# Sparse attention: probabilities copied by SyncE's transfers into float32r buffers and transposed there, one step later

## The chip, the cores and the metric

The kernel runs on one core of one Trainium2 chip. Five engines work side by side, each with its own queue of instructions: TensorE (PE: matmuls and transposes; its loads of the stationary operand are listed as PEld), VectorE (DVE), ScalarE (ACT), GpSimd (POOL) and SyncE (SP), which here issues nearly all transfers. They wait for one another through semaphores. The metric is the device time of one execution in microseconds.

## The reference

Two blocks run one after the other on 256 tokens of width 1024, all in float32: first a band attention, an MLP, a gated recurrence and another MLP; then a block that mixes three branches (gated linear attention, a sparse attention, a cross attention). The change is in the sparse attention, with 8 heads of width 128 and 2 key/value heads:

```python
def dsa_mixer(q, k, v, iq, ik, iw, z, rel_bias):
    ...
        _, idx = lax.top_k(score, topk)            # topk = 64 of 256 keys
        ...
        logits = jnp.einsum('bqcgd,bqncd->bqcgn', qb, k_sel)
        logits = logits + bias                     # relative positions
        logits = jnp.where(valid, logits, -1e30)
        p = jax.nn.softmax(logits, axis=-1)
        o = jnp.einsum('bqcgn,bqncd->bqcgd', p, v_sel)
    return o * jax.nn.silu(z)
```

The kernel does not gather keys: it adds a mask to the logits of all visible keys, so that each head's probabilities are a 256 x 256 lower triangle of blocks of 128, three blocks side by side in 384 columns.

## The kernel before, in words

**Weights.** 1 MB tiles of 128 x 2048 float32 go through a ring of five raw buffers (`RAW`), in the order of one list (`PLAN`). SyncE's `load(u)` waits until TensorE has finished tile u - 5 and then issues the transfer. ScalarE cuts each half tile to float32r (`hi`, L822, at most three tiles kept), VectorE subtracts (`lo`, L1349). A product with the weights is made of three float32r terms: high times high, high times low, low times high. In `half` (L329) the first two are one matmul of 512 columns (L338) and the third one of 256 (L346); `tokens` (L412) makes three matmuls of 512 through `mm3` (L293 to L295). The results of `half` leave in two parts: ScalarE copies the second half of the bank to `bt` (L853), VectorE adds the first (L1363, L1365).

**The sparse-attention loop** (L669 to L688 on TensorE, L1171 to L1186 on ScalarE, L1772 to L1800 on VectorE). It comes directly behind the four `dz` tiles (L665), whose results ScalarE passes through Silu in two pieces (L1169); after the second, the tables for exp and log are loaded again (`preload_act_table_set`, L1170). Each step i of ten takes its projection work from the list `DSA_STEPS`: two halves of `dq` tile 3 in step 0, two of `xq` tile 0 in step 1, one half of `xq` in steps 2 to 7, the two token halves of `gz` tile 0 in steps 8 and 9. Behind that work TensorE does for the heads: the scores of head i (L460, L461), the transposes of the probabilities of head i - 1 (L468), the weighted values of head i - 2 (L473, L474). Between scores and transposes VectorE adds the bias and takes the row maximum (L1787), ScalarE does exp (L907), VectorE divides by the sum (L1419, L1422, semaphore `p_made`). ScalarE copies the three transposed blocks from bank 5 to `PT` (L912). The probabilities lie in two buffers `L[0]`, `L[1]` by turns; VectorE's L1787 of head n waits until the transposes of head n - 2 have read its buffer. GpSimd makes the bias (L2032). After the loop come the rest of `gz` and a stage that needs the gated outputs of all eight heads (`d_low`, L724), with ScalarE's L1199 at its beginning.

**Formats.** The scores, transposes and weighted values are plain float32 matmuls; a float32 matmul shows as two instructions in the trace, a transpose as one. A float32r operand has to come out of an operation that writes float32r, or out of a transfer that copies words.

Of the kernel before, what the change touches and what calls it, by code (L numbers as in the profile page):

```python
# [8 lines left out]
P = 128  # L9
# [3 lines left out]
F32 = mybir.dt.float32  # L13
# [54 lines left out]
ROWS_ADDED = {"wo": 0, "w2_0": 4, "rout": 8, "w2_1": 12}  # L68
ATTN_TILES = [(name, i) for i in range(1, 4) for name in ("wk", "wq")] + [("wo", i) for i in range(3)]
DSA_STEPS = [[("dq", 3, 0), ("dq", 3, 1)], [("xq", 0, 0), ("xq", 0, 1)]]  # L70
DSA_STEPS += [[("xq", i, j)] for i in range(1, 4) for j in range(2)] + [[("gz", 0, 0)], [("gz", 0, 1)]]
INDEX_STEPS = [("dk", 0), ("dk", 1), ("dq", 0), ("dq", 1)]
CROSS_STEPS = [[("xz", 1, 0)], [("xz", 1, 1)], [("xz", 2, 0), ("xz", 2, 1)], [("xz", 3, 0), ("xz", 3, 1)],
               [("tg", 0, 0)], [("tg", 0, 1)]]
# [16 lines left out]
def build(nc, A, out):  # L91
    ctx = ExitStack()

    def sem(name):
        return ctx.enter_context(nc.semaphore(name))
# [11 lines left out]
    toep_in, toep2_in, toep_cut = [sem(f"toep_in{i}") for i in range(4)], sem("toep2_in"), sem("toep_cut")  # L107
    first_in, warm_set, kq_scaled, q_scaled, mk_scaled, tok_made = (
        [sem(f"first_in{i}") for i in range(5)], sem("warm_set"), sem("kq_scaled"), sem("q_scaled"), sem("mk_scaled"), sem("tok_made"))
    eps_set, v_step, a_step = sem("eps_set"), sem("v_step"), sem("a_step")  # L110
    x_high, x_low = sem("x_high"), sem("x_low")
    sq_made, sq_added, rstd_made = sem("sq_made"), sem("sq_added"), sem("rstd_made")
# [40 lines left out]
    def slot(name, i, free=(NC, S), dt=F32, off=0):  # L153
        return place(name, o_slot[i] + off, free, dt)

    def small(name, free, dt=F32):
        n = 4
        for f in free:
            n *= f
        return place(name, region((n + 31) // 32 * 32), free, dt)  # L160

    vec = small("vec", [NV])
    ones = small("ones", [P])
    ident = small("ident", [P])
    gmask = small("gmask", [P])
    o_sq = region(4 * 1024)
    o_tmp = region(5 * 1024)
# [49 lines left out]
    merged = slot("merged", 5, [2, D])  # L217
    ik, low = slot("ik", 5, [S]), slot("low", 5, [S], off=1024)
    sc, wk_, cm = [slot(f"sc{n}", 5, [384], off=2048 + 1536 * n) for n in range(3)]
    rl = [slot(f"rl{n}", 10, [384], off=1536 * n) for n in range(2)]  # L220
    iw, mx8 = slot("iw", 10, [2, 32], off=3072), slot("mx8", 10, [2, 8], off=3328)
    up = slot("up", 10, [P], off=4096)
# [48 lines left out]
    def pe():  # L271
# [192 lines left out]
        def turn(n, blocks, b=5):  # L464
            p.wait_ge(p_made, n + 1)
            done = fill(("turn", n), b)
            for src, dst in blocks:
                m = PE.transpose(bank[b][:, dst:dst + P], L[n % 2][:, src:src + P], ident[:, :])  # L468
            m.then_inc(done, 1)

        def weigh(n, o, V, a, b):
            p.wait_ge(*free["turn", n])
            PE.matmul(o, V[:, 0, a:b], PT[n % 2][:, 0:256], start=True, stop=False)  # L473
            return PE.matmul(o[:, P:S], V[:, 1, a:b], PT[n % 2][:, 256:384], start=False, stop=True)  # L474
# [191 lines left out]
            cols("dz", i, X2, (0, 1) if i % 2 else (4, 5))  # L666

        p.wait_ge(*free["dv", 1])
        for i in range(10):  # L669
            for name, a, b in DSA_STEPS[i]:  # L670
                if name == "gz":
                    tokens("gz", a, X, (6, 3), (b,))
                else:
                    half(name, a, b, X2, (6, 3)[b])
            if i < 8:
                p.wait_ge(*free["dq", i])
                p.wait_ge(*free["dk", i // 4])
                scores(dq[:, i, :], dk[:, i // 4, :], 4, ("s", 16 + i))
            if 1 <= i < 8:
                turn(16 + i - 1, CAUSAL)  # L680
            if i >= 2:
                n = i - 2
                c = (n // 4) * 128
                p.wait_ge(*free["turn", 16 + n])
                done = fill(("dav", n), 7)
                weigh(16 + n, bank[7][:, 0:S], dv, c, c + 128).then_inc(done, 1)
            if i == 8:
                turn(16 + i - 1, CAUSAL)  # L688
        tokens("gz", 1, X, (6, 3))
        for i in range(2, 4):  # L690
            tokens("gz", i, X, (2, 7))

# [109 lines left out]
    def act():  # L802
# [365 lines left out]
                a.wait_ge(*free["dz", 2 * i + 1])  # L1168
                ACTE.activation(sz[:, 2 * i - 2:2 * i + 2, :], sz[:, 2 * i - 2:2 * i + 2, :], ACT.Silu).then_inc(silu_made, 1)  # L1169
        ACTE.preload_act_table_set(LOGS)  # L1170
        for i in range(10):  # L1171
            for name, t, j in DSA_STEPS[i]:
                at_half(name, t, j)
                if name != "gz":
                    second(name, 2 * t + j, scale={"dq": 128 ** -0.5, "xq": 1.0 / 16}[name])
            if 1 <= i <= 8:
                n = i - 1
                a.wait_ge(*full[("av", 7) if n < 2 else ("dav", n - 2)])
                turned(16 + n, 384)
            if i < 8:  # L1180
                a.wait_ge(*free["s", 16 + i])
                soft(16 + i, TT)
            n = i - 2
            if n >= 0:
                a.wait_ge(*free["dav", n])
                ACTE.activation(yh[:, n, :], tmp[n % 2][:, :], ACT.Copy).then_inc(d_high, 1)  # L1186
# [145 lines left out]
    def dve():  # L1332
# [436 lines left out]
            d.wait_ge(d_high, n + 1)  # L1769
            DVE.tensor_tensor(yl[:, n, :], tmp[n % 2][:, :], yh[:, n, :].bitcast(F32), ALU.subtract).then_inc(d_low, 1)  # L1770

        for i in range(10):  # L1772
            for name, t, j in DSA_STEPS[i]:
                at_half(name, t, j)
                if name == "dq":
                    joined(dq[:, 2 * t + j, :], "dq", 2 * t + j, scale=128 ** -0.5)
                elif name == "xq":
                    d.wait_ge(*full["s", 16 + 2 * t + j])
                    joined(xq[:, 2 * t + j, :], "xq", 2 * t + j, scale=1.0 / 16)
            if i < 8:  # L1780
                n = 16 + i
                Lb, s_ = L[n % 2], stat[:, n % 16, :]
                d.wait_ge(*full["s", n])
                d.wait_ge(both_made, i + 1)
                d.wait_ge(*full["turn", n - 2])
                for m, (c, e) in enumerate(TT):
                    x = DVE.tensor_tensor_reduce(out=Lb[:, c:e], in0=bank[4][:, c:e], in1=both[n % 2][:, c:e], scale=-1.0,  # L1787
                                                 scalar=3.4e38, op0=ALU.add, op1=ALU.min, accum_out=s_[:, m:m + 1])
                x.then_inc(freed[4], 1)
            n = i - 2  # L1790
            if n >= 0:
                if n:
                    d_split(n - 1)
                d.wait_ge(*full["dav", n])
                d.wait_ge(silu_made, n // 4 + 1)
                if n >= 2:
                    d.wait_ge(d_low, n - 1)
                DVE.tensor_tensor(tmp[n % 2][:, :], bank[7][:, 0:S], sz[:, n, :], ALU.mult).then_inc(freed[7], 1)
            if i < 8:
                soft(16 + i, TT)  # L1800
# [84 lines left out]
        for i in range(6):  # L1885
            for name, t, j in CROSS_STEPS[i]:
                at_half(name, t, j)
                if name == "xz":
                    to_zx(2 * t + j)
            if i < 4:  # L1890
                n = 24 + i
                Lb, s_ = L[n % 2], stat[:, n % 16, :]
                d.wait_ge(*full["s", n])
                d.wait_ge(*full["turn", n - 2])
                DVE.tensor_scalar(Lb[:, :], bank[4][:, :], -1.0, None, ALU.mult).then_inc(freed[4], 1)
                d.wait_ge(*free["s", n])
                DVE.tensor_reduce(s_[:, 0:2], Lb[:, :].rearrange("p (a b) -> p a b", a=2), AX, ALU.min).then_inc(cross_min, 1)
                if i:
                    pt_lows(i - 1)
                soft(n, [(0, 256), (256, 512)])  # L1900
                r = slice(i * 256, i * 256 + 256)
                d.wait_ge(mv_high, i + 1)
                DVE.tensor_tensor(mvl[:, :, r], mv[:, :, r], mvh[:, :, r].bitcast(F32), ALU.subtract).then_inc(mv_low, 1)
            if i < 2:
                xq_lows(2 + i)
            if i == 4:
                pt_lows(3)
            if 1 <= i <= 4:
                g_gated(i - 1)
            if i >= 3:  # L1910
                gla_low(i - 3)
# [123 lines left out]
    def sp():  # L2035
# [19 lines left out]
        load(3)  # L2055
        load(4)
        SP.dma_start(mem[:, :, :], A["memT"]).then_inc(mem_in, 16)
        for u_ in range(5, TILES):
            load(u_)
            if 5 <= u_ < 9:  # L2060
                i = u_ - 5
                SP.dma_start(T[:, 4 * i:4 * i + 4, :], A["T"][:, 4 * i:4 * i + 4, :]).then_inc(toep_in[i], 16)
            if u_ == T_OF["wo", 0]:
                SP.dma_start(h[:, :, :], A["x"].rearrange("(s p) d -> p s d", p=P)).then_inc(h_in, 16)
            if u_ == T_OF["w1_0", 8]:
                SP.dma_start(bo[:, :], bass.AP(A["bo"].tensor, 0, [[0, P], [1, D]])).then_inc(bo_in, 16)
            if u_ == T_OF["w1_1", 8]:
                SP.dma_start(gF[:, :], bass.AP(A["gF"].tensor, 0, [[0, P], [1, D]])).then_inc(gf_in, 16)
            if u_ == T_OF["wf", 0]:
                s.wait_ge(ox_gated, 4)  # L2070
                SP.dma_start(gP[:, :], bass.AP(A["gP"].tensor, 0, [[0, P], [1, D]])).then_inc(gp_in, 16)
# [98 lines left out]
```

## Time and profile before

| | |
|---|---|
| time, three runs | 977.11 us median (975.89, 977.11, 977.18) |
| profiled execution | span 975.9 us, 13399 instructions |
| TensorE busy | 968.3 us, 99% of the span |
| VectorE, ScalarE, GpSimd busy | 680.5, 588.6, 66.2 us |
| mean granted clock of TensorE | 0.999 of full speed (2.4 GHz) |
| transfers | 180.33 MB, mean 185 GB/s |

The span runs from the first to the last instruction of the one execution that the profiler recorded; its own time is not listed apart from it. Busy is the time in which at least one instruction of an engine is under way. Matmuls overlap in their pipeline, so their cost is read from the distance between starts, not from the duration of one.

### The profile page before, as it was taken

The numbers are of one execution on the slowest core, as the hardware profiler recorded it, in microseconds if no ns is written. First come the engines' busy times: TensorE is split into PE (matmuls) and PEld (weight loads), VectorE is DVE, ScalarE is ACT, GpSimd is POOL, SyncE is SP. The second block draws the span as 40 slices with busy tenths as digits, with TensorE's granted clock in tenths as the row PEclk, the third lists the DMA queues.
The fourth block names the chain that finished last, engine by engine and source line by source line (L and its number), as shares of the span: only waits on it lengthen the run. The fifth ranks groups of instructions, "written<-read, shape, count | busy, mean of one in ns | idle before, by whom it ended". The sixth has DMA issues, their size and how long they took to land.

```text
span 975.9 us, 13399 instructions
## 1 busy us (share of the span) xinstructions
PE 968.3 (99%) x5146; PEld 826.0 (85%) x5146; DVE 680.5 (70%) x1161; ACT 588.6 (60%) x1042; POOL 66.2 (7%) x80
## 2 busy tenths in 40 slices
PE   8999999999999999999999999999999999999997
PEld 6887788888888898888888888888888888988886
DVE  5877786666568789666665588778767554877564
ACT  6777755454457897645454467547876555684443
POOL 1322110000000242000000000000011000000000
PEclk9999999999999999999999999999999999999999
DMA  9753545655455445555655556445543544335551
GB/s 368 296 194 134 184 173 186 224 176 211 174 196 185 146 165 192 182 187 184 226 178 207 177 198 250 173 175 188 198 165 105 193 148 170 132 133 209 177 189 44
DMA packets 27119, 180.33 MB, mean 185 GB/s; under 512 B 2992, under 2 KB 3888, under 8 KB 6320
## 3 DMA queue, kind: packets, MB, share of 16 engines
q1 hardware_dynamic: 26336, 176.98, 50.7%
q0 software_dynamic: 288, 2.10, 0.6%
q8 instruction: 41, 0.67, 0.3%
q10 hardware_dynamic: 432, 0.39, 0.1%
q14 instruction: 22, 0.18, 0.0%
HBM read 178.41 MB, written 1.05 MB: 184 GB/s over the span
## 4 chain that ended last, share of the span: by engine, by line
PE 99%; DMA 1%; DVE 0%; ACT 0%; SPq 0%; issue 0%; DVEq 0%
PE bank L338 25%; PE bank L293 16%; PE bank L295 16%; PE bank L294 16%; PE bank L346 13%; PE bank L308 1%; PE bank L468 1%; PE bank L484 1%; PE bank L589 1%; PE bank L518 1%; PE bank L309 1%; DMA front<-in_front 1%; PE bank L529 1%; PE bank L404 0%; PE bank L399 0%; PE bank L400 0%
## 5 line engine op out<-in xcount | busy, mean ns | idle before, releaser
L1349 DVE TENSOR_TENSOR lo<-raw,hi 128x1024 fp32r<-128x1024 f32 x318 | 375.9, 1229 | 20.1 <-ACT hi L822 19.9
L822 ACT ACTIVATE hi<-raw 128x1024 fp32r<-128x1024 f32 x318 | 320.3, 1050 | 100.1 <-PE bank L295 98.2
L338 PE MATMUL bank<-X,hi 128*128 128x512 f32 x1016 | 266.3, 394 | 0.0
L338 PEld LDWEIGHTS bank<-X,hi 128*128 128x128 f32 x1016 | 185.0, 189 | 32.8
L346 PEld LDWEIGHTS bank<-X,lo 128*128 128x128 f32 x1016 | 138.5, 190 | 10.1
L346 PE MATMUL bank<-X,lo 128*128 128x256 f32 x1016 | 141.6, 282 | 0.0
L853 ACT ACTIVATE bt<-bank 128x256 f32<-128x256 f32 x135 | 51.0, 380 | 141.5 <-PE bank L338 133.1
L1363 DVE TENSOR_TENSOR zr<-bank,bt 128x256 f32<-128x256 f32 x64 | 27.2, 424 | 108.9 <-ACT bt L853 108.9
L293 PE MATMUL bank<-hi,zh 128*128 128x512 f32 x256 | 100.0, 390 | 0.0
L295 PE MATMUL bank<-hi,zl 128*128 128x512 f32 x256 | 99.8, 390 | 0.0
L294 PE MATMUL bank<-lo,zh 128*128 128x512 f32 x256 | 99.6, 389 | 0.0
L293 PE MATMUL bank<-hi,X 128*128 128x512 f32 (+1 forms) x176 | 67.9, 386 | 0.0
L295 PE MATMUL bank<-hi,X 128*128 128x512 f32 (+1 forms) x176 | 66.9, 380 | 0.0
L294 PE MATMUL bank<-lo,X 128*128 128x512 f32 (+1 forms) x176 | 66.8, 380 | 0.0
L295 PEld LDWEIGHTS bank<-hi,zl 128*128 128x128 f32 x256 | 48.1, 188 | 10.4
L294 PEld LDWEIGHTS bank<-lo,zh 128*128 128x128 f32 x256 | 48.1, 188 | 10.2
L293 PEld LDWEIGHTS bank<-hi,zh 128*128 128x128 f32 x256 | 48.2, 188 | 8.8
L997 ACT ACTIVATE zh<-zf 128x256 fp32r<-128x256 f32 x64 | 26.6, 416 | 21.3 <-DVE zf L1520 21.3
L295 PEld LDWEIGHTS bank<-hi,X 128*128 128x128 f32 x176 | 33.1, 188 | 6.4
L293 PEld LDWEIGHTS bank<-hi,X 128*128 128x128 f32 x176 | 33.1, 188 | 6.2 <-issue 0.3
L294 PEld LDWEIGHTS bank<-lo,X 128*128 128x128 f32 x176 | 33.1, 188 | 6.0
L907 ACT ACTIVATE L<-L,stat 128x256 f32<-128x256 f32 (+1 forms) x56 | 25.5, 457 | 20.4 <-DVE stat L1482 9.8
(345 smaller groups left out, 1420.5 us busy)
## 6 DMA issues: line engine op xcount, KB each, us to landing
raw<-in_w SPq DMA_DIRECT2D x64, 1024.0 KB, 4.7
raw<-in_rin SPq DMA_DIRECT2D x8, 1024.0 KB, 4.8
raw<-in_wk SPq DMA_DIRECT2D x4, 1024.0 KB, 10.3
raw<-in_wq SPq DMA_DIRECT2D x4, 1024.0 KB, 8.3
raw<-in_wo SPq DMA_DIRECT2D x4, 1024.0 KB, 4.7
raw<-in_mk SPq DMA_DIRECT2D x4, 1024.0 KB, 4.8
raw<-in_mv SPq DMA_DIRECT2D x4, 1024.0 KB, 4.8
raw<-in_rout SPq DMA_DIRECT2D x4, 1024.0 KB, 4.6
```

The lines of the kernel that those rows point to most:

```text
L293: PE.matmul(o, ah, bh, start=start, stop=False)
L294: PE.matmul(o, ah, bl, start=False, stop=False)
L295: return PE.matmul(o, al, bh, start=False, stop=stop)
L308: PE.matmul(bank[b][:, :], wh[:, c:c + P], both_, start=k_ == 0, stop=False, skip_group_check=True)
L338: return PE.matmul(bank[b][:, :], wh[:, c:c + P], x[:, k_, :, :].rearrange("p a b -> p (a b)"), start=k_ == 0, stop=k_ == NC - 1, skip_gro ...
L346: PE.matmul(bank[b][:, 0:S], wl[:, c:c + P], x[:, k_, 0, :], start=False, stop=False, skip_group_check=True)
L822: ACTE.activation(hi[u_ % HIS][:, c], raw[u_ % RAW][:, c], ACT.Copy).then_inc(hi_cut, 1)
L853: ACTE.activation(bt[n % BT][:, :], bank_of[key][:, S:2 * S], func, scale=scale, **kw).then_inc(bt_made, 1)
L907: i = ACTE.activation(Lb[:, c:e], Lb[:, c:e], ACT.Exp, scale=-1.0, bias=s_[:, m:m + 1], accum_out=s_[:, 2 + m:3 + m])
L997: ACTE.activation(zh[i % 3][:, j, :], zf[c % 4][:, :], ACT.Copy).then_inc(z_high, 1)
L1349: DVE.tensor_tensor(lo[u_ % RAW][:, c], raw[u_ % RAW][:, c], hi[u_ % HIS][:, c].bitcast(F32), ALU.subtract).then_inc(lo_cut, 1)
L1363: DVE.tensor_tensor(dst, first, rest, ALU.add).then_inc(free[key][0], 1)
```

## The change

- A float32r identity `turner` is made by ScalarE with a copy of `ident`, after the reload of the tables that follows the `dz` tiles. TensorE waits for it (`turner_made`) before the loop.
- SyncE issues a transfer for each head (`move`), which copies the 384 words per row of `L` into one of two float32r buffers `Lt`, when the probabilities are made. The list `MOVES` says ahead of which weight load each stands. VectorE's L1787 waits for these copies, in place of the transposes, before it overwrites `L`.
- TensorE transposes from `Lt` with `turner` in float32r (`turn_moved`), two steps after the scores instead of one; the weighted values follow three steps after the scores. The loop has eleven steps; the new last one takes the first token half of `gz` tile 1, which came right behind the loop.
- The two waits in the cross attention are widened, so that its logits don't overwrite `L` before the last copies.

```diff
--- before.py
+++ after.py
@@ -68,7 +68,9 @@
 ROWS_ADDED = {"wo": 0, "w2_0": 4, "rout": 8, "w2_1": 12}
 ATTN_TILES = [(name, i) for i in range(1, 4) for name in ("wk", "wq")] + [("wo", i) for i in range(3)]
 DSA_STEPS = [[("dq", 3, 0), ("dq", 3, 1)], [("xq", 0, 0), ("xq", 0, 1)]]
-DSA_STEPS += [[("xq", i, j)] for i in range(1, 4) for j in range(2)] + [[("gz", 0, 0)], [("gz", 0, 1)]]
+DSA_STEPS += [[("xq", i, j)] for i in range(1, 4) for j in range(2)] + [[("gz", 0, 0)], [("gz", 0, 1)], [("gz", 1, 0)]]
+MOVES = {T_OF["xq", 0] + RAW: [0], T_OF["xq", 1] + RAW: [1, 2], T_OF["xq", 2] + RAW: [3, 4], T_OF["xq", 3] + RAW: [5, 6],
+         T_OF["gz", 0] + RAW: [7]}
 INDEX_STEPS = [("dk", 0), ("dk", 1), ("dq", 0), ("dq", 1)]
 CROSS_STEPS = [[("xz", 1, 0)], [("xz", 1, 1)], [("xz", 2, 0), ("xz", 2, 1)], [("xz", 3, 0), ("xz", 3, 1)],
                [("tg", 0, 0)], [("tg", 0, 1)]]
@@ -107,6 +109,7 @@
     toep_in, toep2_in, toep_cut = [sem(f"toep_in{i}") for i in range(4)], sem("toep2_in"), sem("toep_cut")
     first_in, warm_set, kq_scaled, q_scaled, mk_scaled, tok_made = (
         [sem(f"first_in{i}") for i in range(5)], sem("warm_set"), sem("kq_scaled"), sem("q_scaled"), sem("mk_scaled"), sem("tok_made"))
+    turner_made, p_moved = sem("turner_made"), [sem(f"p_moved{i}") for i in range(2)]
     eps_set, v_step, a_step = sem("eps_set"), sem("v_step"), sem("a_step")
     x_high, x_low = sem("x_high"), sem("x_low")
     sq_made, sq_added, rstd_made = sem("sq_made"), sem("sq_added"), sem("rstd_made")
@@ -162,6 +165,7 @@
     vec = small("vec", [NV])
     ones = small("ones", [P])
     ident = small("ident", [P])
+    turner = small("turner", [P], F32R)
     gmask = small("gmask", [P])
     o_sq = region(4 * 1024)
     o_tmp = region(5 * 1024)
@@ -217,6 +221,7 @@
     merged = slot("merged", 5, [2, D])
     ik, low = slot("ik", 5, [S]), slot("low", 5, [S], off=1024)
     sc, wk_, cm = [slot(f"sc{n}", 5, [384], off=2048 + 1536 * n) for n in range(3)]
+    Lt = [slot(f"Lt{n}", 5, [384], F32R, off=3584 + 1536 * n) for n in range(2)]
     rl = [slot(f"rl{n}", 10, [384], off=1536 * n) for n in range(2)]
     iw, mx8 = slot("iw", 10, [2, 32], off=3072), slot("mx8", 10, [2, 8], off=3328)
     up = slot("up", 10, [P], off=4096)
@@ -468,6 +473,14 @@
                 m = PE.transpose(bank[b][:, dst:dst + P], L[n % 2][:, src:src + P], ident[:, :])
             m.then_inc(done, 1)
 
+        def turn_moved(i):
+
+            p.wait_ge(p_moved[i % 2], 16 * (i // 2 + 1))
+            done = fill(("turn", 16 + i), 5)
+            for src, dst in CAUSAL:
+                m = PE.transpose(bank[5][:, dst:dst + P].bitcast(F32R), Lt[i % 2][:, src:src + P], turner[:, :])
+            m.then_inc(done, 1)
+
         def weigh(n, o, V, a, b):
             p.wait_ge(*free["turn", n])
             PE.matmul(o, V[:, 0, a:b], PT[n % 2][:, 0:256], start=True, stop=False)
@@ -666,7 +679,8 @@
             cols("dz", i, X2, (0, 1) if i % 2 else (4, 5))
 
         p.wait_ge(*free["dv", 1])
-        for i in range(10):
+        p.wait_ge(turner_made, 1)
+        for i in range(11):
             for name, a, b in DSA_STEPS[i]:
                 if name == "gz":
                     tokens("gz", a, X, (6, 3), (b,))
@@ -676,17 +690,15 @@
                 p.wait_ge(*free["dq", i])
                 p.wait_ge(*free["dk", i // 4])
                 scores(dq[:, i, :], dk[:, i // 4, :], 4, ("s", 16 + i))
-            if 1 <= i < 8:
-                turn(16 + i - 1, CAUSAL)
-            if i >= 2:
-                n = i - 2
+            if 2 <= i < 10:
+                turn_moved(i - 2)
+            if i >= 3:
+                n = i - 3
                 c = (n // 4) * 128
                 p.wait_ge(*free["turn", 16 + n])
                 done = fill(("dav", n), 7)
                 weigh(16 + n, bank[7][:, 0:S], dv, c, c + 128).then_inc(done, 1)
-            if i == 8:
-                turn(16 + i - 1, CAUSAL)
-        tokens("gz", 1, X, (6, 3))
+        tokens("gz", 1, X, (6, 3), (1,))
         for i in range(2, 4):
             tokens("gz", i, X, (2, 7))
 
@@ -1168,19 +1180,20 @@
                 a.wait_ge(*free["dz", 2 * i + 1])
                 ACTE.activation(sz[:, 2 * i - 2:2 * i + 2, :], sz[:, 2 * i - 2:2 * i + 2, :], ACT.Silu).then_inc(silu_made, 1)
         ACTE.preload_act_table_set(LOGS)
-        for i in range(10):
+        ACTE.activation(turner[:, :], ident[:, :], ACT.Copy).then_inc(turner_made, 1)
+        for i in range(11):
             for name, t, j in DSA_STEPS[i]:
                 at_half(name, t, j)
                 if name != "gz":
                     second(name, 2 * t + j, scale={"dq": 128 ** -0.5, "xq": 1.0 / 16}[name])
-            if 1 <= i <= 8:
-                n = i - 1
+            if 2 <= i <= 9:
+                n = i - 2
                 a.wait_ge(*full[("av", 7) if n < 2 else ("dav", n - 2)])
                 turned(16 + n, 384)
             if i < 8:
                 a.wait_ge(*free["s", 16 + i])
                 soft(16 + i, TT)
-            n = i - 2
+            n = i - 3
             if n >= 0:
                 a.wait_ge(*free["dav", n])
                 ACTE.activation(yh[:, n, :], tmp[n % 2][:, :], ACT.Copy).then_inc(d_high, 1)
@@ -1769,7 +1782,7 @@
             d.wait_ge(d_high, n + 1)
             DVE.tensor_tensor(yl[:, n, :], tmp[n % 2][:, :], yh[:, n, :].bitcast(F32), ALU.subtract).then_inc(d_low, 1)
 
-        for i in range(10):
+        for i in range(11):
             for name, t, j in DSA_STEPS[i]:
                 at_half(name, t, j)
                 if name == "dq":
@@ -1782,12 +1795,15 @@
                 Lb, s_ = L[n % 2], stat[:, n % 16, :]
                 d.wait_ge(*full["s", n])
                 d.wait_ge(both_made, i + 1)
-                d.wait_ge(*full["turn", n - 2])
+                if i < 2:
+                    d.wait_ge(*full["turn", n - 2])
+                else:
+                    d.wait_ge(p_moved[i % 2], 16 * (i // 2))
                 for m, (c, e) in enumerate(TT):
                     x = DVE.tensor_tensor_reduce(out=Lb[:, c:e], in0=bank[4][:, c:e], in1=both[n % 2][:, c:e], scale=-1.0,
                                                  scalar=3.4e38, op0=ALU.add, op1=ALU.min, accum_out=s_[:, m:m + 1])
                 x.then_inc(freed[4], 1)
-            n = i - 2
+            n = i - 3
             if n >= 0:
                 if n:
                     d_split(n - 1)
@@ -1891,6 +1907,7 @@
                 n = 24 + i
                 Lb, s_ = L[n % 2], stat[:, n % 16, :]
                 d.wait_ge(*full["s", n])
+                d.wait_ge(p_moved[n % 2], 16 * 4)
                 d.wait_ge(*full["turn", n - 2])
                 DVE.tensor_scalar(Lb[:, :], bank[4][:, :], -1.0, None, ALU.mult).then_inc(freed[4], 1)
                 d.wait_ge(*free["s", n])
@@ -2055,7 +2072,16 @@
         load(3)
         load(4)
         SP.dma_start(mem[:, :, :], A["memT"]).then_inc(mem_in, 16)
+        def move(i):
+            n = 16 + i
+            if i >= 2:
+                s.wait_ge(*full["turn", n - 2])
+            s.wait_ge(p_made, n + 1)
+            SP.dma_start(Lt[i % 2][:, :].bitcast(F32), L[n % 2][:, 0:384]).then_inc(p_moved[i % 2], 16)
+
         for u_ in range(5, TILES):
+            for i in MOVES.get(u_, ()):
+                move(i)
             load(u_)
             if 5 <= u_ < 9:
                 i = u_ - 5
```

## Rows read from the trace of the kernel before

**Rows 1.** The page: busy times, and the chain that ended last, by engine.

```profile
PE 968.3 (99%) x5146; PEld 826.0 (85%) x5146; DVE 680.5 (70%) x1161; ACT 588.6 (60%) x1042; POOL 66.2 (7%) x80
...
PE 99%; DMA 1%; DVE 0%; ACT 0%; SPq 0%; issue 0%; DVEq 0%
```

**Rows 2.** TensorE's waits, whole program: total us, times, longest us.

```profile
PE bank L496 <- POOL warm L1995: 1.3, 1, 1.3
PE bank L378 <- ACT hi L920: 1.1, 1, 1.1
```

**Rows 3.** Timeline of TensorE in the loop: start, us, instruction, xcount.

```profile
724.08 0.38 PE L461 MATMUL bank<-dk,dq 128*128 128x128 f32 x2
724.30 0.49 PE L468 MATMUL bank<-ident,L 128*128 128x128 f32 x3
724.62 0.60 PE L473 MATMUL bank<-PT,dv 128*128 128x256 f32 x2
725.06 0.38 PE L474 MATMUL bank<-PT,dv 128*128 128x128 f32 x2
...
728.51 0.39 PE L461 MATMUL bank<-dk,dq 128*128 128x128 f32 x2
...
753.95 0.59 PE L473 MATMUL bank<-PT,dv 128*128 128x256 f32 x2
```

**Rows 4.** Timeline of TensorE, from the last half of dz into dq.

```profile
707.79 2.00 PE L338 MATMUL bank<-X,hi 128*128 128x512 f32 x8
...
712.43 1.12 PE L346 MATMUL bank<-X,lo 128*128 128x256 f32 x8
```

**Rows 5.** Groups of TensorE's loads by form: busy us, mean ns of one.

```profile
L468 PEld LDWEIGHTS bank<-ident,L 128*128 128x128 f32 x88 | 10.3, 140 | 1.9 <-issue 0.2
...
L529 PEld LDWEIGHTS bank<-PT,v 128*64 128x64 f32 x64 | 3.9, 136 | 3.6 <-issue 2.5
...
L460 PEld LDWEIGHTS bank<-dk,dq 128*128 128x128 f32 x16 | 3.0, 190 | 0.3
```

**Rows 6.** Timeline of all engines, from the last dz result into the loop.

```profile
708.22 0.38 ACT L853 ACTIVATE bt<-bank 128x256 f32<-128x256 f32 x1 [2.41 <-PE bank L338]
708.64 0.42 DVE L1363 TENSOR_TENSOR sz<-bank,bt 128x256 f32<-128x256 f32 x1 [2.37 <-ACT bt L853]
...
709.10 1.06 ACT L1169 ACTIVATE sz<-sz 128x1024 f32<-128x1024 f32 x1 [0.49 <-DVE sz L1363]
...
710.18 1.28 ACT L1170 ACT_TABLE_LOAD   x1
...
711.47 1.06 ACT L822 ACTIVATE hi<-raw 128x1024 fp32r<-128x1024 f32 x1
```

**Rows 7.** Groups of ScalarE by form: two small operations, mean ns of one.

```profile
L1186 ACT ACTIVATE yh<-tmp 128x256 fp32r<-128x256 f32 x8 | 3.2, 404 | 2.1 <-DVE tmp L1798 2.1
...
L1151 ACT ACTIVATE sq<-gb 128x128 f32<-128x128 f32 x4 | 1.2, 294 | 0.0
```

**Rows 8.** Timeline at the start of the kernel, where TensorE waits for ScalarE.

```profile
8.57 1.14 ACT L920 ACTIVATE hi<-front 128x512 fp32r<-128x512 f32 x2
...
9.24 0.73 PE L378 MATMUL bank<-hi,X 128*128 128x512 f32 x2 [1.14 <-ACT hi L920]
...
9.81 0.62 PE L381 MATMUL bank<-hi,X 128*128 128x512 f32 x2
```

**Rows 9.** Timeline of one head: scores, weight load issued, probabilities made.

```profile
719.87 0.59 PE L460 MATMUL bank<-dk,dq 128*128 128x256 f32 x2
720.06 0.33 SPq L2043 DMA_DIRECT2D raw<-in_gz  x1
...
722.95 0.55 DVE L1422 TENSOR_SCALAR L<-L,stat 128x256 f32<-128x256 f32 x2
```

**Rows 10.** Transfers by issue: KB each, median us from issue to landing.

```profile
raw<-in_gz SPq DMA_DIRECT2D x4, 1024.0 KB, 4.7
...
out<-res SPq DMA_DIRECT2D x4, 256.0 KB, 2.0
...
sc<-in_cm ACTq DMA_DIRECT2D x1, 192.0 KB, 5.3
```

**Rows 11.** Line L1199 alone: xcount, durations ns (min/median/max), first and last start us.

```profile
L1199 ACT ACTIVATE at<-bank x4: 277/278/278, 771.8 to 810.6; 128x128 f32<-128x128 f32 x4
```

**Rows 12.** Timeline at the start of the kernel: TensorE's warm-up matmuls.

```profile
1.33 3.78 PE L496 MATMUL bank<-warm 128*128 128x512 f32 x4 [1.33 <-POOL warm L1995]
```

## The prediction

> **What bounds the kernel now.** I read the page first, and in it the busy times and the chain that ended last [rows 1]. TensorE is busy 968.3 of 975.9 us, and 99% of the chain is its own matmuls. Then the list of TensorE's waits [rows 2]: two entries in the whole program, 1.3 and 1.1 us, both in its first ten microseconds. So nothing hides TensorE anywhere in the region of the change: an instruction that gets shorter there is won in full, and any wait that is put into TensorE's queue is lost in full, unless whatever it waits for is already done. The third view is TensorE's timeline through the sparse-attention loop [rows 3]. One step has a period of 4.43 us (724.08 to 728.51 between the same pair of score matmuls): half a weight tile, the scores, three transposes, the weighted values.
>
> **The transposes.** 24 of them (eight heads, three blocks) change from float32 to float32r. The next instruction starts 0.32 us after the first of three [rows 3] (724.30 to 724.62), so one takes 107 ns, and the eight heads together 8 x 0.32 = 2.6 us. This is all that the changed format could possibly return. No float32r matmul of 128 columns stands in the trace. From below, the float32r streams give a price [rows 4]: eight of 512 columns in 2.00 us, last one about 0.39, make (2.00 - 0.39) / 7 = 230 ns each; eight of 256 in 1.12, last one 0.28, make 120 ns. Carried on to 128 columns that is 120 - 110 / 2 = 65 ns, a gain of 24 x 42 = 1.0 us. From above, a float32 matmul of 128 columns is two passes of 107 ns [rows 3] (724.08 to 724.30, two instructions); if float32r at this short size falls back to that, a transpose costs 0.22 us, a loss of 24 x 0.11 = 2.6 us. Between them lies no gain, if the loading of the stationary operand sets the pace: a load of 64 columns is recorded at 136 ns and one of 128 at 190 [rows 5], so 64 columns more cost 54 ns and 128 about 107. I take 65 ns, because the transposes' own loads are recorded at 140 ns [rows 5], as short as the 64-column ones, and so do not look like the limit. Term: -1.0 us, bounds -1.0 and +2.6.
>
> The Trainium skill, "TensorE: Matmul & The Clock Gate", section "LDWEIGHTS (loading the stationary operand)", states a load time that goes with columns alone, columns / 1.2 in ns, an estimate of 107 ns for 128. The pair of load rows agrees with it, the transposes' load row does not. By that rule the transposes would gain nothing, and the sum below would be +3.9 instead of +2.9 us.
>
> **The transposing matrix, and the wait for it.** This is the largest term. ScalarE makes the float32r identity `turner` with one new copy, and TensorE gets a wait for it ahead of the loop, that is ahead of the first half of the `dq` tile 3 and not ahead of the first transpose two steps later. Everything that follows is queued behind that wait. So I ask when ScalarE gets there. The copy stands behind the second Silu and the reload of the exponential tables. In the trace [rows 6]: the last `dz` half leaves its bank with the 0.38 us ScalarE copy at 708.22; VectorE adds the two parts at 708.64, 0.42 us; Silu runs from 709.10, 1.06 us; the table load from 710.18, 1.28 us, to 711.46. The new copy then starts where the weight cut L822 starts now, at 711.47. Its price is that of a 128x128 ScalarE operation, 294 ns [rows 7] (the 128x256 copy to float32r beside it takes 404), so it ends at 711.76. TensorE starts the `dq` half at present at 707.79 + 0.23 = 708.02: the eight matmuls of the row at 707.79 are the last of `dz` and seven of `dq` [rows 4]. Nothing that ScalarE and VectorE do in this chain can be earlier, since it begins with the end of the very `dz` matmuls that TensorE has just run. For the restart I have one row: at the start of the kernel ScalarE's operation ends at 8.57 + 0.62 = 9.19, TensorE begins at 9.24, and its first two matmuls take 0.73 us where a steady pair takes 0.62 [rows 8]; 0.05 us of signal and 0.11 of a load that nothing covers. So TensorE goes on at 711.92 instead of 708.02. Term: +3.9 us, bounds 3.5 (copy nearly free, load covered) and 4.1 (copy at 0.40).
>
> **The copies.** Eight copies of 192 KB on SyncE's queue. For the probabilities of one head: scores start at 719.87, the scaling on VectorE ends at 722.95 + 0.55 = 723.50, 3.6 us later [rows 9]. The transposes now come two steps after the scores, 2 x 4.43 + 0.65 = 9.5 us after their start, which leaves 5.9 us for a copy. No copy inside the chip's buffer is in the trace; the nearest rows are 2.0 us (256 KB out) and 5.3 us (192 KB in) [rows 10]. Either fits. Every second copy goes out while a weight tile is still landing: that tile is issued at 720.06 [rows 9], takes 4.7 us [rows 10], and ends at 724.8; a copy that has to queue behind it lands 2.0 us later, 6.9 us after its scores, with 2.6 to spare; at 5.3 us it would be 0.7 late. I take nothing, with four heads x 0.7 = 2.8 us as the upper bound. VectorE's new wait on the same copies, in front of the next logits of that buffer and of all that follows in its step, falls at the same time and has the same slack. SyncE's weight loads stand behind the copies in its order. The one directly behind an even copy waits for the end of the half tile before the next scores anyway, 4.43 us after the scores, and the copy is released at 3.6: it holds up nothing, and 0.33 us to issue it fits too [rows 9].
>
> **The shifted step.** The loop grows from ten steps to eleven by taking half of a `gz` tile that followed it: no matmul is added. The order of scores, transposes and weighted values inside a step stays, each transpose merely belongs to the head before. The last head's weighted values come one half tile, some 2.8 us, later; the stage that needs them begins at about 771 us [rows 11], some 17 us after the present last ones at 753.95 [rows 3]. That slack covers it.
>
> **Sum.** +3.9 - 1.0 = +2.9 us. The profiled execution spans 975.9 us, and the lowest of the three times shown is 975.89, so hardly anything lies around the span; the median, 977.11, is 1.2 above. Against the span this is 978.8, against the median 980.0, and 980.0 is the forecast: 0.30% slower. About 0.2%, 2 us, is what a measurement of this kernel can tell from no change.
>
> **The rivals.**
> *The clock falls in the gap.* TensorE would stand still for 3.9 us. The longest idle times that the trace has, 1.3 and 1.1 us [rows 2], say nothing of one this long; after the second the matmuls go on at the 230 ns of full speed [rows 8] (from 9.81, two in 0.62). The price of the lower level is to be read at the start: four warm-up instructions of 512 columns take 3.78 us [rows 12], where two passes of 256 cost 0.44 [rows 3] (724.62 to 725.06), so four of 512 should be 1.7 us; 2.1 us are lost in such a stretch. That gives 982.1. The same page of the Trainium skill, Part 1, says that TensorE's clock halves after idle time, from 2.4 to 1.2 GHz, and comes back after sustained work. No row has such a gap, so I give this a chance of 0.18.
>
> *Float32r at 128 columns is dearer.* +2.6 instead of -1.0: 983.6. For it: the kernel's other float32r matmuls are all of 256 or 512 columns, so no row speaks against it. Against: the straight line through the two sizes. Chance 0.15.
>
> *The copies come late.* Four heads by 0.7 us, 982.8. For: copies behind a weight tile in one queue; against: 2.6 us of slack at the price of the 2.0 us row. Chance 0.06.
>
> *Not slower: the wait is (nearly) met.* One place, the wait ahead of the loop. If the copy of the identity is done by the time TensorE arrives, only the transposes are left: 976.1, no difference that can be told. It decides from a stall of 2.9 us downward, which after the gain of 1.0 leaves less than 2 us: ScalarE would have to be through by 710.8, ahead of the end of its table load. For it only that ScalarE's records show the table load as a separate instruction, whose place could differ; against it the chain of four dependent operations in rows 6. Chance 0.08.
>
> The forecast itself, clock held and transposes between 65 and 107 ns, has 0.53: 979.6 to 981.2. The range goes from 978.8, the smaller stall with the full gain less some tenths of scatter, to 983.8, the dear transposes. Slower by over 0.2% holds in all but the last rival and the low edge of the forecast: 0.88; same 0.11; faster 0.01, as all transposes together are worth 2.6 us and only at no cost at all would they get there.
>
> **What the profile after would show.** TensorE's waits get a new entry of 3.7 to 3.9 us, on the first `dq` half, released by the new ScalarE copy; before and after it the timeline has no gap. Three transposes take 0.20 us instead of 0.32. No wait for a DMA appears on TensorE in the loop. The page's granted clock stays at full level in the slice around 708 us. Wrong would be: no gap at 708 us, a gap at each head's transposes, or transposes of 0.32 us and more.

## The result and the profile after

The changed kernel takes 982.66 us (median of 5 executions, 981.95 to 983.49), the kernel before 977.18 (5 executions, 975.89 to 977.89). The ratio is 1.0056, with an interval of 1.0044 to 1.0068: slower by 5.5 us. The forecast was 980.0 in a range of 978.8 to 983.8. The range held the time and the direction was right; the likeliest case was not the one that came, a rival was.

The page after, its busy times and the chain by engine (answering to [rows 1]):

```profile
span 981.4 us, 13414 instructions
...
PE 970.7 (99%) x5146; PEld 827.5 (84%) x5146; DVE 680.3 (69%) x1161; ACT 589.1 (60%) x1043; POOL 66.1 (7%) x80
...
PE 98%; DMA 1%; ACT 0%; DVE 0%; issue 0%; SPq 0%; DVEq 0%
```

TensorE has the same 5146 matmuls and is busy for 2.4 us longer; the other 3.1 us of the longer span are more idle time. Its waits (answering to [rows 2]; total us, times, longest us) name one of 3.6 us that was not there, while the one at L383 (the former L378) is 0.5 us shorter:

```profile
PE bank L343 <- ACT turner L1183: 3.6, 1, 3.6
PE bank L509 <- POOL warm L2012: 1.3, 1, 1.3
PE bank L383 <- ACT hi L932: 0.6, 1, 0.6
```

The timeline of all engines at that place (answering to [rows 6]; L1183 is the new copy, L343 the former L338):

```profile
708.21 0.39 PE L343 MATMUL bank<-X,hi 128*128 128x512 f32 x1
...
708.64 0.38 ACT L865 ACTIVATE bt<-bank 128x256 f32<-128x256 f32 x1 [2.40 <-PE bank L343]
709.06 0.42 DVE L1376 TENSOR_TENSOR sz<-bank,bt 128x256 f32<-128x256 f32 x1 [2.36 <-ACT bt L865]
...
709.52 1.06 ACT L1181 ACTIVATE sz<-sz 128x1024 f32<-128x1024 f32 x1 [0.49 <-DVE sz L1376]
710.59 1.28 ACT L1182 ACT_TABLE_LOAD   x1
711.88 0.31 ACT L1183 ACTIVATE turner<-ident 128x128 fp32r<-128x128 f32 x1
...
712.25 0.96 PE L343 MATMUL bank<-X,hi 128*128 128x512 f32 x3 [3.64 <-ACT turner L1183]
```

From the last `dz` matmul to the first of `dq` it is 708.21 to 712.25, 4.04 us, where 0.23 is the usual distance: 3.8 us lost. Then come the two `dq` halves, on TensorE's timeline up to the first scores:

```profile
712.25 2.15 PE L343 MATMUL bank<-X,hi 128*128 128x512 f32 x7 [3.64 <-ACT turner L1183]
714.20 1.91 PE L351 MATMUL bank<-X,lo 128*128 128x256 f32 x8
715.91 2.57 PE L343 MATMUL bank<-X,hi 128*128 128x512 f32 x8
718.31 1.12 PE L351 MATMUL bank<-X,lo 128*128 128x256 f32 x8
719.27 0.40 PE L343 MATMUL bank<-X,hi 128*128 128x512 f32 x1
719.51 0.60 PE L465 MATMUL bank<-dk,dq 128*128 128x256 f32 x2
```

Eight matmuls of 256 columns take 1.91 us and then again 1.12; those of 512, 2.57 and elsewhere 2.00. From the first of them to the scores it is 719.51 - 712.25 = 7.26 us, before 713.61 - 708.02 = 5.59: another 1.7 us. The scores that end the 5.59 us, on TensorE's timeline before:

```profile
713.61 0.59 PE L460 MATMUL bank<-dk,dq 128*128 128x256 f32 x2
```

The busy times by stretch say what it is. The columns are the stretch, its length, the busy time (and instructions) of PE, PEld, DVE, ACT and POOL, then the granted clock (1.00 is 2.4 GHz, 0.50 is 1.2), the DMA share and GB/s:

```profile
708.00:712.00 4.00, 0.60 (x5) 0.29 (x3) 1.56 (x2) 2.84 (x4) 0.00 (x0) 1.00 0.54 190
712.00:716.00 4.00, 3.75 (x16) 3.36 (x17) 0.00 (x0) 1.14 (x2) 0.00 (x0) 0.71 0.17 72
716.00:720.00 4.00, 4.00 (x21) 3.42 (x21) 1.56 (x2) 1.62 (x3) 0.00 (x0) 0.86 0.02 4
720.00:740.00 20.00, 20.00 (x121) 17.83 (x120) 14.53 (x46) 13.08 (x35) 5.43 (x9) 1.00 0.56 197
```

The clock went to its lower level behind the gap and came back while TensorE worked on. It did not fall at once, as a shorter stretch shows:

```profile
712.00:714.00 2.00, 1.75 (x7) 1.46 (x8) 0.00 (x0) 1.14 (x2) 0.00 (x0) 0.92 0.34 143
```

A mean of 0.92 over 2 us leaves 0.3 us at the lower level. If the clock stayed there once it had fallen, it fell at about 713.7, by this estimate 1.4 us after TensorE had begun again at 712.25. The page's second part shows it as 9 in every slice of 24 us; a stretch of a few us is needed to see it. At the later steps of the loop, TensorE's timeline (answering to [rows 3]):

```profile
737.74 0.38 PE L466 MATMUL bank<-dk,dq 128*128 128x128 f32 x2
737.88 0.45 PE L481 MATMUL bank<-turner,Lt 128*128 128x128 f32 x3
738.17 0.66 PE L486 MATMUL bank<-PT,dv 128*128 128x256 f32 x2
738.67 0.38 PE L487 MATMUL bank<-PT,dv 128*128 128x128 f32 x2
...
742.12 0.38 PE L466 MATMUL bank<-dk,dq 128*128 128x128 f32 x2
```

A step has 742.12 - 737.74 = 4.38 us instead of 4.43. Eight heads save 0.4 us. Behind the loop, the next stage begins at 776.48 instead of 770.98, 5.5 us later, and nothing changes after that. The two timelines there, after and before:

```profile
776.48 0.60 PE L709 MATMUL bank<-gq,kd 128*128 128x128 f32 x4
```

```profile
770.98 0.60 PE L697 MATMUL bank<-gq,kd 128*128 128x128 f32 x4
```

The balance is 3.8 + 1.7 - 0.4 = 5.1, and 0.4 us by which this execution was already behind ahead of the loop (the same matmul at 708.21, not 707.79). It was so from the start, where the change does nothing: the second matmuls at L390 begin at 10.65 us, those of the kernel before (L385) at 10.27.

### The profile page after: what moved, and what is told of

It is laid out like the page before. It is cut to its first block, busy times and chain, and to the rows that moved or that the text cites. A ratio compares the mean times of both kernels' runs of the same rounds, so it can differ in the third digit from the quotient of the medians.

```text
span 981.4 us, 13414 instructions
## 1 busy us (share of the span) xinstructions
PE 970.7 (99%) x5146; PEld 827.5 (84%) x5146; DVE 680.3 (69%) x1161; ACT 589.1 (60%) x1043; POOL 66.1 (7%) x80
## 4 chain that ended last, share of the span: by engine, by line
PE 98%; DMA 1%; ACT 0%; DVE 0%; issue 0%; SPq 0%; DVEq 0%
PE bank L343 25%; PE bank L298 16%; PE bank L300 16%; PE bank L299 16%; PE bank L351 13%; PE bank L313 1%; PE bank L497 1%; PE bank L473 1%; PE bank L602 1%; DMA front<-in_front 1%; PE bank L531 1%; PE bank L314 1%; PE bank L542 1%; PE bank L486 0%; PE bank L409 0%; PE bank L404 0%
## 5 line engine op out<-in xcount | busy, mean ns | idle before, releaser
L343 PE MATMUL bank<-X,hi 128*128 128x512 f32 x1016 | 267.3, 395 | 3.6 <-ACT turner L1183 3.6
L343 PEld LDWEIGHTS bank<-X,hi 128*128 128x128 f32 x1016 | 185.6, 189 | 36.8 <-ACT turner L1183 4.0
```

The lines of the kernel that those rows point to most:

```text
L343: return PE.matmul(bank[b][:, :], wh[:, c:c + P], x[:, k_, :, :].rearrange("p a b -> p (a b)"), start=k_ == 0, stop=k_ == NC - 1, skip_gro ...
```

## The experiments

Four theories stand against one another: the whole loss is the gap at the wait plus the lower clock behind it; part of it comes from the copies on SyncE or the shifted step; the clock falls for another reason than the gap; the float32r transposes are dearer than thought.

**The wait moved to its use.** TensorE's wait for the identity, put ahead of the first transposes:

```diff
         p.wait_ge(*free["dv", 1])
-        p.wait_ge(turner_made, 1)
         for i in range(11):
...
             if 2 <= i < 10:
+                p.wait_ge(turner_made, 1)
                 turn_moved(i - 2)
```

> The changed kernel with TensorE's wait for the float32r identity moved from ahead of the loop to ahead of the first transposes, two steps later. Theory (the whole loss is the gap at the wait, 3.8 us, and the half-speed clock behind it, 1.7 us; the transposes give back 0.4 us; the copies cost nothing): no wait of TensorE on the identity's copy, granted clock at full level around 712 us, 976.8 us, ratio 0.9996. Rival (part of the loss comes from the copies or from the shifted step): 978 us or more, with waits of TensorE or gaps inside the loop.

Measured: 976.85 us, ratio 0.9995 (0.9986 to 1.0004). TensorE's waits and the stretch behind the former gap, in that kernel's profile:

```profile
PE bank L509 <- POOL warm L2012: 1.3, 1, 1.3
PE bank L383 <- ACT hi L932: 0.5, 1, 0.5
...
712.00:716.00 4.00, 4.00 (x25) 3.52 (x24) 2.44 (x7) 2.71 (x6) 0.46 (x1) 1.00 0.34 104
```

One moved line takes away all 5.5 us, and the clock stays up. The copies, the shifted step and float32r together cost nothing that can be told. This is also the best version of the change, and it is the same as the kernel before within the measurement.

**The wait alone.** The kernel before with the identity's copy and the wait, and nothing else of the change (the declarations of `turner` and of its semaphore are left out here):

```diff
         ACTE.preload_act_table_set(LOGS)
+        ACTE.activation(turner[:, :], ident[:, :], ACT.Copy).then_inc(turner_made, 1)
         for i in range(10):
...
         p.wait_ge(*free["dv", 1])
+        p.wait_ge(turner_made, 1)
         for i in range(10):
```

> The kernel before, with only the float32r identity's copy on ScalarE and TensorE's wait for it ahead of the loop added; transposes, order and transfers are those of before. Theory: 977.2 + 3.8 + 1.7 = 982.7 us, a gap of 3.6 to 3.9 us and some 5 us at a lower granted clock behind it. Rival (the clock falls for another reason than the gap, such as the new transfers): 981.0 us, with the clock at full level.

Measured: 982.67 us, ratio 1.0057 (1.0044 to 1.0069), the whole loss with neither transfers nor float32r transposes. Its five executions take 980.96, 982.67, 983.28, 982.63 and 984.19 us at mean granted clocks of 1.0, 0.997, 0.995, 0.998 and 0.996. The first is the profiled one, and it kept the clock. (The mean counts what lies behind TensorE's last matmul too, 0.68 from 974 to 976 us in the kernel before, so the time tells two executions apart better than the mean.) Its wait, and the first `dq` matmuls behind it:

```profile
PE bank L340 <- ACT turner L1174: 3.6, 1, 3.6
...
711.66 1.90 PE L340 MATMUL bank<-X,hi 128*128 128x512 f32 x7 [3.64 <-ACT turner L1174]
713.40 1.12 PE L348 MATMUL bank<-X,lo 128*128 128x256 f32 x8
...
717.39 0.59 PE L462 MATMUL bank<-dk,dq 128*128 128x256 f32 x2
```

The same idle 3.64 us, and the matmuls at full speed: this execution shows the gap's price alone, 980.96 - 977.2 = 3.8 us. So the two prices are separate, and the clock does not fall in every execution. To the scores it takes 717.39 - 711.66 = 5.73 us here, not 5.59: of the 1.7 us above, 0.1 belongs to the restart, and some 1.5 to the clock. What decides whether it falls in an execution is not shown; the length of the wait alone does not, as 3.64 us came out both ways.

**A shorter gap.** The copy between the second Silu and the table load:

```diff
                 ACTE.activation(sz[:, 2 * i - 2:2 * i + 2, :], sz[:, 2 * i - 2:2 * i + 2, :], ACT.Silu).then_inc(silu_made, 1)
+        ACTE.activation(turner[:, :], ident[:, :], ACT.Copy).then_inc(turner_made, 1)
         ACTE.preload_act_table_set(LOGS)
-        ACTE.activation(turner[:, :], ident[:, :], ACT.Copy).then_inc(turner_made, 1)
```

> The changed kernel with the identity's copy on ScalarE between the second Silu and the reload of the tables, so that TensorE's gap shrinks by the 1.28 us of the reload, to about 2.5 us. Theory A (the clock falls at a gap of this length too): 977.2 - 0.4 + 2.6 + 1.7 = 981.1 us. Theory B (a gap of this length does not lower it): 979.4 us, the granted clock at full level.

Measured: 980.82 us, ratio 1.0035 (1.0023 to 1.0048). Five of its six executions lie at 980.73 to 981.34 us with a mean clock of 0.997, one at 979.28 with 0.999: both theories' numbers come, the one in five of six, the other once. In the profiled execution TensorE's wait is down to 2.2 us, and the matmuls behind it are slow:

```profile
PE bank L343 <- ACT turner L1182: 2.2, 1, 2.2
...
710.38 2.73 PE L343 MATMUL bank<-X,hi 128*128 128x512 f32 x7 [2.22 <-ACT turner L1182]
712.91 1.85 PE L351 MATMUL bank<-X,lo 128*128 128x256 f32 x8
```

Here too the fall came after the restart: TensorE is back at 710.38, and the granted clock is 1.00 from 710 to 711 us and 0.58 from 711 to 712.

**A gap of under a microsecond.** The copy ahead of the second Silu's wait:

```diff
             kept("dz", i)
+            if i == 3:
+                ACTE.activation(turner[:, :], ident[:, :], ACT.Copy).then_inc(turner_made, 1)
             if i % 2:
...
         ACTE.preload_act_table_set(LOGS)
-        ACTE.activation(turner[:, :], ident[:, :], ACT.Copy).then_inc(turner_made, 1)
```

> The changed kernel with the identity's copy on ScalarE between the last copy of a dz result and the second Silu, so that TensorE's gap shrinks to about 1 us. Both theories: clock at full level, as after the gap of 1.1 us at the start of the kernel before; 977.2 - 0.4 + 1.0 = 977.8 us. If the clock falls even here, 979.5 us.

Measured: 977.69 us, ratio 1.0006 (0.9998 to 1.0015), the wait 0.7 us, all eleven executions between 977.41 and 978.49, no stretch at a lower clock in the profile.

**A longer gap.** The wait alone, with a chain of twelve more copies ahead of the one that gives the signal (`step` and `own` make each wait for the one before):

```diff
+        for i in range(12):
+            step(ACTE.activation(turner[:, :], ident[:, :], ACT.Copy))
+            own()
         ACTE.activation(turner[:, :], ident[:, :], ACT.Copy).then_inc(turner_made, 1)
```

> The kernel before with the wait alone, and ahead of the identity's copy twelve more copies on ScalarE, each waiting for the one before, some 0.33 us each: a gap longer by about 4 us, some 7.8 us. Theory A (the lower clock costs once per gap, whatever its length): 977.2 + 7.8 + 1.7 = 986.7 us. Theory B (a longer gap means a longer stretch at the lower clock): 988 us or more, with the lower clock seen over more than 6 us behind the gap.

Measured: 986.84 us, ratio 1.0094 (1.0077 to 1.0111). All four executions have mean clocks of 0.993 to 0.997. The wait, the stretches behind it and TensorE's timeline:

```profile
PE bank L340 <- ACT turner L1177: 7.7, 1, 7.7
...
708.00:716.00 8.00, 0.77 (x6) 0.45 (x4) 1.56 (x2) 6.33 (x15) 0.00 (x0) 0.80 0.37 131
716.00:720.00 4.00, 3.50 (x11) 2.85 (x12) 0.00 (x0) 1.36 (x3) 0.00 (x0) 0.55 0.00 0
720.00:724.00 4.00, 4.00 (x26) 3.60 (x25) 1.56 (x2) 1.53 (x3) 0.00 (x0) 1.00 0.02 4
...
716.50 3.29 PE L340 MATMUL bank<-X,hi 128*128 128x512 f32 x7 [7.73 <-ACT turner L1177]
719.63 1.11 PE L348 MATMUL bank<-X,lo 128*128 128x256 f32 x8
...
723.60 0.59 PE L462 MATMUL bank<-dk,dq 128*128 128x256 f32 x2
```

The last part of the gap by itself:

```profile
714.00:716.00 2.00, 0.00 (x0) 0.00 (x0) 0.00 (x0) 1.81 (x7) 0.00 (x0) 0.50 0.00 0
```

The granted clock is at its lower level while TensorE does nothing at all: here it fell while TensorE stood still, where behind the two shorter waits it fell after the restart. The slow work behind the gap is no longer than behind the shorter ones: from 716.50 to the scores at 723.60 it is 7.10 us against 5.59, 1.5 us lost, some 0.1 of it the restart if that costs the same here. Theory A holds for these lengths, a price once per gap.

**Copies and shift, without float32r.** From the kernel with the wait at its use, the copied words transposed in plain float32 (the buffers `Lt` are declared float32 to match):

```diff
-                m = PE.transpose(bank[5][:, dst:dst + P].bitcast(F32R), Lt[i % 2][:, src:src + P], turner[:, :])
+                m = PE.transpose(bank[5][:, dst:dst + P], Lt[i % 2][:, src:src + P], ident[:, :])
```

> The changed kernel with the wait at its use, and the copied probabilities transposed in plain float32 with the old identity: the copies and the shifted step without float32r. Theory (copies and shift are free): 977.2 us, ratio 1.0000, the loop's step at 4.43 us again. Rival (copies or shift cost or win something, and the float32r transposes hide it): off by more than 0.4 us, with TensorE waits in the loop.

Measured: 977.57 us, ratio 1.0002 (0.9993 to 1.0011), no TensorE wait in the loop. Copies and shift are free. Against their own runs of the kernel before, this kernel stands at +0.2 us and the one with the wait at its use at -0.4; the two intervals overlap, and only the timelines tell them apart, with a step of 4.43 us here and 4.38 there.

**The transposes by themselves.** Each head's three made five times over, in float32r (from the kernel with the wait at its use) and plain (from the kernel before):

```diff
-            for src, dst in CAUSAL:
+            for src, dst in 5 * CAUSAL:
```

```diff
-            for src, dst in blocks:
+            for src, dst in (5 if 16 <= n < 24 else 1) * blocks:
```

> The changed kernel with the wait at its use and each head's three float32r transposes made five times over (the same result): 96 more of them, in runs of 15, so that their own spacing shows without the edges. At 65 ns, as the prediction had it: 976.8 + 96 x 0.065 = 983.1 us. At 80 ns plus a fixed cost at the edges: 984.5 us. At 95 ns, the spacing that the three show with their edges: 985.9 us.

> The kernel before with the three float32 transposes of each sparse-attention head made five times over: at 107 ns each, 977.2 + 96 x 0.107 = 987.5 us. If 107 ns is the pace of something beside the transposes themselves (a semaphore, the neighbours), less than 986 us.

Measured: 985.10 us (ratio 1.0081, 1.0067 to 1.0094) and 987.68 us (1.0109, 1.0094 to 1.0125). For 96 more transposes that is 8.25 and 10.35 us (against 976.85 and 977.33), 86 and 108 ns each. One run of 15 in float32r, then one in plain float32, on the timelines of these two kernels:

```profile
739.00 1.35 PEld L481 LDWEIGHTS bank<-turner,Lt 128*128 128x128 f32 x15
739.03 1.46 PE L481 MATMUL bank<-turner,Lt 128*128 128x128 f32 x15
```

```profile
736.86 1.67 PEld L468 LDWEIGHTS bank<-ident,L 128*128 128x128 f32 x15
736.97 1.80 PE L468 MATMUL bank<-ident,L 128*128 128x128 f32 x15
```

With the last one's 0.25 and 0.27 us taken off, 14 distances make 1.21 and 1.53 us, 86 and 109 ns. The loads stand at the same distances: (1.35 - 0.14) / 14 = 86 and (1.67 - 0.14) / 14 = 109.

**What sets that pace.** Twelve narrow transposes of 64 rows into 64 columns ahead of the three, overwritten by them; the stationary operand keeps 128 columns. The edit in float32r, from the kernel with the wait at its use; the plain one, on the kernel before, is alike:

```diff
+            for src, dst in 4 * CAUSAL:
+                PE.transpose(bank[5][:, dst:dst + 64].bitcast(F32R), Lt[i % 2][0:64, src:src + P], turner[0:64, 0:64])
             for src, dst in CAUSAL:
```

> As the changed kernel with the wait at its use, and ahead of each head's three float32r transposes twelve narrow ones, of 64 rows into 64 columns, whose results are overwritten: the stationary operand has 128 columns as before, only 64 columns stream. If the load of the stationary operand sets the pace of 86 ns: again 86 ns each. If the stream does: about half, 43 to 55 ns.

> The kernel before with twelve such narrow transposes in plain float32 ahead of each head's three. If the stream sets the pace of 108 ns: about 54 ns each. If the load does: 86 ns, the load that float32r shows, or 108 again.

Measured once each: 986.71 and 985.42 us, in which each head's switch to 64 rows adds a distance of its own (the first narrow one starts 0.32 us behind the scores' last pair), so only the timelines count. Float32r, then plain:

```profile
740.14 1.06 PEld L481 LDWEIGHTS bank<-turner,Lt 64*128 64x128 f32 x12
740.15 1.17 PE L481 MATMUL bank<-turner,Lt 64*128 64x64 f32 x12
```

```profile
730.89 0.82 PEld L469 LDWEIGHTS bank<-ident,L 64*128 64x128 f32 x12
730.90 0.96 PE L469 MATMUL bank<-ident,L 64*128 64x64 f32 x12
```

Float32r keeps its pace: (1.17 - 0.25) / 11 = 84 ns. Plain float32 falls to (0.96 - 0.22) / 11 = 67. That is more than the 54 of a pace set by the stream alone. So the pace of the plain transposes goes, in part, with what the edit halves, and that of the float32r ones with something that it leaves as it was. The edit halves rows and streamed columns together; that it is the stream in the plain case is the likelier reading, and not shown apart from the rows. That the load of the stationary operand sets the float32r pace fits the loads' distances of 84 and 86 ns but is not shown apart from other costs per instruction.

## Why the prediction was right and where it failed

**The wait for the identity: right.** Its place, its releaser, and its size: +3.9 us forecast, 3.8 measured, and 3.8 in the execution that kept the clock. The chain of four operations was read step by step as it came; the copy took 0.31 us instead of 0.294. The rival "not slower" fell with it.

**The clock: the step that failed.** The forecast took the granted clock to stay at full level in the slice around 708 us. It fell to the lower level, and the rival "The clock falls in the gap", at 0.18, is what happened: 982.1 against 982.66. Its price was put at 2.1 us from the warm-up at the start; behind the gap it was some 1.5, or 1.7 with the restart. That the start runs at the lower level was argued from the spacing alone: the profile's rows give a granted clock of 1.00 there. The chance was too small for a reason that the text itself gave: the longest idle times in the trace, 1.3 and 1.1 us, say nothing of 3.9. That an idle time three times longer than any seen leaves the clock alone was assumed, not read. The sign named for it, the page's digit in the slice around 708 us, could not have shown the fall: it stays at 9. The Trainium skill, "TensorE: Matmul & The Clock Gate", Part 1, says that the clock halves after idle time; the 0.50 granted from 714 to 716 us, inside the long gap, agrees. By wait, over all executions:

| TensorE's wait | kernel | executions whose time shows the clock lowered |
|---|---|---|
| 0.7 us | copy ahead of the Silu | 0 of 11 |
| 2.2 us | copy ahead of the tables | 5 of 6 |
| 3.6 us | changed kernel; wait alone | 5 of 5; 4 of 5 |
| 7.7 us | longer wait | 4 of 4 |

Only the profiled execution of each kernel shows the stretch itself; the others are counted by their time. For 0.7 us no execution stands apart. The count is not beyond doubt: of 49 executions of the kernel before, which has no such wait, one took 979.15 us, the others at most 977.89.

**The transposes: right sign, mis-sized.** The term was -1.0 us from 65 ns each, the straight line through two sizes of float32r matmul. Measured are 86 ns in a run, 97 with the edges in the loop (738.17 - 737.88 = 0.29 us for three, where 0.20 was forecast and 0.32 was before), and, at 0.05 us for each of eight steps, -0.4 us in all. The line through two sizes extends the streamed columns' share, and at this size the pace no longer follows it. The short record of 140 ns for a load, on which 65 ns was chosen, was no proof that loads are not the limit: the distance between loads, not their duration, is what counts: the 15 in a row stand at 86 and at 109 ns with the same 140 ns on record for a load. The fallback to two passes (+2.6 us) did not happen, and that rival fell. The Trainium skill's rule, same page, "LDWEIGHTS (loading the stationary operand)", gave no gain at an estimated 107 ns; 86 lies between it and the forecast, and the plain narrow transposes at 67 ns with a stationary operand of 128 columns come in under 107 too. The measurement decides.

**The copies and the shifted step: right, free.** The copies land 2.2 us after their issue, as the nearest row of 2.0 us had it, and neither TensorE nor VectorE waits for one:

```profile
Lt<-L SPq DMA_DIRECT2D x8, 192.0 KB, 2.2
```

The rival of late copies fell; copies and shift alone measure 1.0002.

**The base.** The text took the lowest time, 975.89 us, as that of the profiled execution, with hardly anything around the span. Every execution with both numbers has 1.25 to 1.41 us around it (982.66 at a span of 981.4, 976.74 at 975.4), so the profiled one took about 977.2. The forecast, given against the median, does not change.

The two misses went the same way, 1.7 + 0.6 us, and make up the distance from 980.0 to 982.66 to within 0.4, which is about what this execution lost at its start. That the time lies in the range is in part luck: the upper edge, 983.8, was set for dear transposes, which did not come, and not for a lower clock.

## What to carry to other kernels

Where the bounding engine never waits, the place of a new wait counts for more than the cost of the new work: the same copy, waited for two steps later, cost nothing. A gap in TensorE's work is priced at its own length and, for the waits of 2.2 us and more tried here, in most executions at some 1.5 us more for the lower clock; a clock that has never been tried at that length is not to be taken as held. And a cost at a size that is not in the trace is not to be read off a line through larger sizes without asking what else could set the pace there, such as the load that each transpose needs.

## What the runs showed of the hardware

- In a wait of 7.7 us the granted clock fell while TensorE stood still (0.50 from 714 to 716) and was back at 1.00 in the 4 us from 720, with TensorE at work since 716.50. Behind waits of 3.6 and 2.2 us it fell only after TensorE had begun again (0.92 from 712 to 714 us with a start at 712.25; 1.00 and 0.58 in the two us from 710 with a start at 710.38). By the times, a wait of 3.6 us kept it in one execution of ten, one of 2.2 us in one of six.
- A float32r transpose of 128 x 128 takes 86 ns in a run, a plain float32 one 108; halving rows and streamed columns leaves the first at 84 and brings the second to 67.
- A copy of 192 KB from buffer to buffer on SyncE's queue lands in 2.2 us while weight tiles of 1 MB come in on the same queue.
